# Attention scores as three single-pass products of rounded queries and keys and their rests

## The chip, the cores and the metric

The kernel runs on one NeuronCore of one Trainium2 chip. The metric is the device time of one execution in microseconds (us). The engines are TensorE (PE in the profile, PEld for its weight loads), VectorE (DVE), ScalarE (ACT), GpSimd (POOL) and SyncE (SP, which here issues most DMAs). Each runs its own queue of instructions in order, and they wait for each other by semaphores.

## What is computed

The reference is a backbone of two layers over 256 latent tokens and 256 context tokens, 1024 features wide. In each layer the normalised and modulated tokens go through one projection whose columns feed three mixers that stand beside each other: a state-space scan (SSD), attention with grouped heads, and a long convolution (Hyena). Their outputs go through one output projection, and a SwiGLU block follows. What matters here is the attention:

```
q = rope2d(rmsnorm(split_heads(proj[q columns], 8), q_norm_g)) * ATTN_SCALE
k = rope2d(rmsnorm(split_heads(proj[k columns], 2), k_norm_g))
s  = einsum('bqgrd,bkgd->bgrqk', q, k)         # 4 query heads to each of 2 key heads
pr = softmax(s)                                 # latent rows see context and latent keys
o  = einsum('bgrqk,bkgd->bqgrd', pr, v)
```

A head has 64 features. In the first layer context tokens are queries too, and see only the 256 context keys. In the last layer only the latent tokens are queries, and they see all 512 keys. All data is float32; the gains of queries and keys are eight times larger than drawn, so scores are large.

## The kernel before

All tokens stand as columns: h_hi and h_lo hold the normalised tokens as a float32r value (the rounded number, which PE multiplies in one pass) and a float32r rest. Weights come in pieces of 128x1024 through a ring of four buffers: SP loads w_raw, ACT rounds it to w_hi (round_w, line 1381), DVE subtracts to w_lo (split_w, line 1736), and PE forms w_hi*hi + w_hi*lo + w_lo*hi in PSUM (lines 684 to 686). A load of piece i waits until PE is done with piece i-4.

The order on each engine is written out by hand as a sequence of steps s, one for each weight piece of the input projection. PE's step s calls at_piece(s), multiplies half a piece, calls in_piece(s), and multiplies the other half. ACT and DVE walk through the same s in loops of their own. In layer 0 a step of PE has 512 tokens, in layer 1 from the Hyena columns on 256. Inside these steps the mixers' small work is spread:

- Steps 13 to 24: the scan's states. PE multiplies in in_piece (lines 982 and 988), DVE scales and adds (lines 2018 to 2030), and PE's next product waits for DVE.
- Steps 20 to 23: ACT scales the heads of token tile t = s - 20 in qk.
- Steps 21 to 24 (S_ROPE): DVE rotates tile t = s - 21 into hbuf (two buffers; lines 2069 to 2082). From tile 2 on it waits until PE has turned the tile two before. Tiles 2 and 3 are context and are only scaled (line 2078). In layer 1 these two have keys alone.
- Steps 23 to 26 (S_TURN): PE transposes tile t = s - 23 into PSUM bank 6 (512 columns of queries, line 960) and bank 7 (128 columns of keys, line 961), and ACT copies both to qkT (lines 1541 and 1542) and signals qkT_ready. PE waits for qkT_ready before it turns the next tile into the same banks.
- DVE's step 24 and 27 fold the Hyena input (line 2090), step 25 gates the scan (line 2095). Each even step has the convolutions (lines 1901 and 1905), each step one split_w.

The attention itself stands in the output stage. It goes over 16 pairs of heads in layer 0 (4 token tiles of 4 pairs) and 8 in layer 1. For pair i PE's scores(i) multiplies qkT of the two heads (partitions 0 to 63 and 64 to 127) with the keys into banks 4 and 5, for 512 keys in tiles 0 and 1 and 256 in tiles 2 and 3; DVE takes the row maxima (line 2161); ACT forms the exponentials (line 1561), after which these banks are free for the next pair; PE transposes the probabilities (line 1140), and ACT and DVE copy them; PE multiplies with the values (line 1159) and spreads the reciprocals of the sums (line 1164); DVE divides (lines 2186 and 2187). Between pairs PE does parts of the output projection (part_half), which DVE adds to the tokens.

The score products are float32 on both sides:

```
for j in range(2):
    if i > 0:
        p.after("probs_ready")
    row = slice(64 * j, 64 * j + 64)
    last = mm(ps[:, 4 + j, 0:(4 - t0) * P]..., qkT[row, t, b, :], qkT[row, t0:4, 4, :], start=True, stop=True)
p.sig(last, "scores")
```

Of the kernel before, what the change touches and what calls it, by code (L numbers as in the profile page):

```python
# [10 lines left out]
F32 = mybir.dt.float32  # L11
F32R = mybir.dt.float32r
BF16 = mybir.dt.bfloat16
ACT = mybir.ActivationFunctionType
ALU = mybir.AluOpType
AX_X = mybir.AxisListType.X

P = 128
# [62 lines left out]
S_SQUARES, S_ROOTS, S_ROPE, S_TURN = 18, 20, 21, 23  # L81
# [142 lines left out]
def backbone(nc, x, c, ctx_in, c_ctx, w_mod, b_mod, norm1_g, w_in, ssd_conv_w, ssd_conv_b, ssd_a_log,  # L224
# [3 lines left out]
    with ExitStack() as stack:  # L228
# [3 lines left out]
        def at(name, kb, shape, dt=F32):  # L232
            return nc.alloc_sbuf_tensor_at(name, [P] + shape, dt, offset=base + int(kb * KB))

        def sem(name):
# [55 lines left out]
        dsel = at("dsel", 207.6875, [16])  # L291
        hsqs, hbuf = at("hsqs", 112, [2, QKW]), at("hbuf", 112, [2, QKW])
        ropt = at("ropt", 117, [QKW])
        qkT = at("qkT", 132, [4, 5, P])


        t_filt, t_sum, t_diff = at("t_filt", 104, [2, D]), at("t_sum", 112, [2, 512]), at("t_diff", 116, [2, 512])
# [20 lines left out]
        halves = [at("v_even", 172, [4, 2, P]), at("v_odd", 176, [4, 2, P])]  # L318
        y_low, y_high = at("y_low", 34, [4, P]), at("y_high", 36, [4, P])
        y_odds = [at("y_odd0", 32, [4, P]), at("y_odd1", 38, [4, P])]  # L320
        rec = at("rec", 154, [P])
        hrs, ars = at("hrs", 180, [T]), at("ars", 182, [T])

        y_nat = at("y_nat", 16, [2, D])
# [3 lines left out]
        ps = stack.enter_context(nc.psum_tensor("ps", [P, 8, 512], F32))  # L328
# [24 lines left out]
            "g_psum", "gT_ready", "cum_rows", "decay_exp", "mt_ready", "y_head_done", "acc_read",  # L353
            "xw_ready", "state_psum", "yoff_psum", "y_gated", "y_rms", "y_normed",
            "feat_psum", "f_hi_ready", "feat_read", "ssd_lo",
            "qk_ready", "heads_squared", "head_ss", "heads_scaled", "heads_ready", "heads_transposed", "qkT_ready",
            "scores", "row_max", "probs_ready", "rec_ready", "turned_psum", "probT_act", "probT_dve", "pv_done", "o_ready",
            "att_sq", "att_summed", "att_rms", "att_normed", "att_hi", "att_ready", "part_half", "part_read", "tail_half", "tail_block",
            "vx_transposed", "vn_ready", "spec_psum", "yspec_ready", "conv_psum", "y_odd_ready", "yhy_part",
# [231 lines left out]
        def _(pe):  # L591
            mm, transpose = nc.tensor.matmul, nc.tensor.transpose
            p = Program(pe, "pe")
# [201 lines left out]
            for k in range(KD):  # L795
# [5 lines left out]
                for t in range(4):  # L801
                    last = transpose(ps[:, k % 4, t * P:(t + 1) * P], x_nat[:, t, k * P:(k + 1) * P], ident)
                p.sig(last, "x_transposed")
            pe.wait_ge(small_full, 16 * SMALL_LOADS)
            for i in range(DEPTH):
                transpose(ps[:, 6, i * NV:i * NV + NA], stag[0:NA, i, 0, :], ident[0:NA, 0:NA])
                last = transpose(ps[:, 6, i * NV + NA:(i + 1) * NV], stag[0:NB, i, 1, :], ident[0:NB, 0:NB])
            p.sig(last, "vec_transposed")
            p.after("x_rms")
            for t in range(4):  # L810
                last = mm(ps[:, STAT, t * P:(t + 1) * P], st4[:, t:t + 1].to_broadcast([P, P]), ident, start=True, stop=True)
            p.sig(last, "rms_psum")

            for l in range(DEPTH):
                n = tokens(l)
                tiles = n // P
# [35 lines left out]
                if l == 1:  # L852
# [4 lines left out]
                    for b, col, src in ((0, 0, t_sum1), (1, P, t_sum1), (2, 4 * P, t_diff1), (3, 3 * P, t_diff1), (7, 5 * P, t_sum1)):  # L857
                        for t in range(2):
                            last = mm(ps[:, b, :], c_fwd[:, t, col:col + P], src[:, t, :], start=(t == 0), stop=(t == 1))
# [36 lines left out]
                def at_piece(s):  # L896
# [54 lines left out]
                    if S_TURN <= s < S_TURN + 4:  # L951
                        t = s - S_TURN
                        if t == 0:
                            p.after("decay_exp", 2)
                        else:
                            p.after("qkT_ready")
                        p.after("heads_ready")
                        if t < tiles:
                            for b in range(4):
                                transpose(ps[:, 6, b * P:(b + 1) * P], hbuf[:, t % 2, b * P:(b + 1) * P], ident)  # L960
                        p.sig(transpose(ps[:, 7, 0:P], hbuf[:, t % 2, 512:QKW], ident), "heads_transposed")
                    if s == S_FEAT:
                        p.after("qkT_ready")
                        p.after("y_normed")
                        p.after("acc_read")
                        to_features(ysum, tiles, FEAT_BANK[l])
# [149 lines left out]
                def scores(i):  # L1116


                    t, b = i // 4, i % 4
                    t0 = 0 if t < 2 else 2  # L1120
                    for j in range(2):
                        if i > 0:
                            p.after("probs_ready")
                        row = slice(64 * j, 64 * j + 64)
                        last = mm(ps[:, 4 + j, 0:(4 - t0) * P].rearrange("p (t k) -> p t k", k=P), qkT[row, t, b, :],  # L1125
                                  qkT[row, t0:4, 4, :], start=True, stop=True)
                    p.sig(last, "scores")

                def turn_probs(i):
# [93 lines left out]
                for ch in range(4):  # L1223
                    i = g0 + PARTS + ch
# [473 lines left out]
        def _(dve):  # L1698
# [138 lines left out]
            for l in range(DEPTH):  # L1837
# [36 lines left out]
                for s in range(2, 32):  # L1874
# [177 lines left out]
                    if S_ROPE <= s < S_ROPE + 4:  # L2052
                        t = s - S_ROPE
                        p.after("heads_scaled")
                        if t == 0:
                            p.own("head_ss")
                        else:
                            p.own("heads_ready")
                        if t >= 2:
                            p.after("heads_transposed")  # L2060

                        parts = [(hbuf[:, t % 2, 512:QKW].rearrange("p (h e) -> p h e", e=HD), 512, QKW, 1)]
                        if t < tiles:
                            q4 = hbuf[:, t % 2, 0:512].rearrange("p (b j e) -> p j b e", j=2, e=HD)
                            parts += [(q4[:, j], 256 * j, 256 * j + 256, 0) for j in range(2)]
                        for dst, c0, c1, g in parts:
                            cnt = (c1 - c0) // HD
                            if t < 2:
                                p.link(TT(dst, heads(qk[:, t, c0:c1]), gcos[:, t, g:g + 1, :].to_broadcast([P, cnt, HD]), ALU.mult))
                                src = qk[:, t, c0:c1].rearrange("p (h a w d) -> p h a w d", a=2, w=2, d=16)  # L2070
                                tmp = ropt[:, c0:c1].rearrange("p (h a w d) -> p h a w d", a=2, w=2, d=16)
                                sine = gsin[:, t, g, :].rearrange("p (a w d) -> p a w d", w=2, d=16)
                                for w in range(2):
                                    for a in range(2):
                                        p.link(TT(tmp[:, :, a, w, :], src[:, :, a, 1 - w, :],
                                                  sine[:, a:a + 1, w, :].to_broadcast([P, cnt, 16]), ALU.mult))
                            else:
                                ins = TT(dst, heads(qk[:, t, c0:c1]), qkg[:, l, g:g + 1, :].to_broadcast([P, cnt, HD]), ALU.mult)
                        if t < 2:
                            p.settle()  # L2080
                            for dst, c0, c1, g in parts:
                                ins = TT(dst, dst, heads(ropt[:, c0:c1]), ALU.add)
                        p.sig(ins, "heads_ready")
                    if s in S_FOLD:
                        p.own("v_product")
                        v2 = 2 * S_FOLD.index(s)
                        v4 = hyv[:, v2:v2 + 2, 0:n].rearrange("p k (s t) -> p k s t", t=L)
                        for part, op in zip(halves, (ALU.add, ALU.subtract)):
                            for j in range(2):
                                ins = TT(part[:, v2 + j, 0:n // L, :], v4[:, j, :, 0:P], v4[:, j, :, L - 1:P - 1:-1], op)  # L2090
                        p.sig(ins, "hyv_ready")
# [318 lines left out]
```

## Time and profile before

| what | value |
|---|---|
| median of 3 runs | 1260.55 us (1259.12 to 1261.43) |
| profiled execution | 1259.23 us |
| its span, first to last instruction | 1257.4 us |
| mean granted clock of PE | 0.995 of full speed |
| busy share of DVE, ACT | 64%, 41% |
| DMA | 171.89 MB, 137 GB/s |

The span is the profile's own; the execution's time has 1.8 us more around it. Starts of instructions in rows are in us from the span's start. A busy share is the time in which at least one instruction of the engine was under way; PE's matmuls overlap, since one begins while the one before drains, so the time that one takes of PE is read from start to start.

### The profile page before, as it was taken

How to read it: one execution, taken by the hardware profiler on the slowest of the kernel's cores; microseconds unless marked ns; L12 is line 12 of the kernel's file. 1: busy time of each engine (PE TensorE's matmuls, PEld its weight loads, DVE VectorE, ACT ScalarE, POOL GpSimd, SP SyncE). 2: the span in 40 equal slices, each digit the busy share in tenths (PEclk: the TensorE clock that was granted, in tenths of full speed). 3: DMA queues.
4: the chain of work that ended last, by engine and by line, in shares of the span. 5: the costliest groups of instructions: out<-in, count | busy, mean ns of one | idle time of the engine just before them, and what ended most of it. 6: DMA issues, size and time to landing. Idle time of an engine off the chain costs nothing. (4 is left out here: it accounts for less than half of the span.)

```text
span 1257.4 us, 17502 instructions
## 1 busy us (share of the span) xinstructions
PE 1209.7 (96%) x7166; PEld 988.7 (79%) x7166; DVE 799.4 (64%) x1291; ACT 520.6 (41%) x903; POOL 1.7 (0%) x8
## 2 busy tenths in 40 slices
PE   6999999999999999999999999999988999999998
PEld 4666877777676778888887788678787778999997
DVE  5664357968766737767556565565689776555554
ACT  4352445451544432331123222456555455443444
POOL 0000000000000000000000000000000000000000
PEclk9999999999999999999999999999999999999999
DMA  9742343421011145555655444224334223655653
GB/s 340 230 134 99 108 144 104 165 84 51 18 34 51 56 167 179 184 201 187 192 193 194 160 166 163 80 67 134 87 98 118 68 52 117 189 182 184 184 176 126
DMA packets 132392, 171.89 MB, mean 137 GB/s; under 512 B 9268, under 2 KB 112342, under 8 KB 132312
## 3 DMA queue, kind: packets, MB, share of 16 engines
q1 hardware_dynamic: 131828, 170.58, 42.0%
q8 instruction: 57, 0.93, 0.3%
q10 hardware_dynamic: 484, 0.18, 0.1%
q14 instruction: 23, 0.19, 0.0%
HBM read 169.69 MB, written 1.05 MB: 136 GB/s over the span
## 5 line engine op out<-in xcount | busy, mean ns | idle before, releaser
L1736 DVE TENSOR_TENSOR w_lo<-w_raw,w_hi 128x1024 fp32r<-128x1024 f32 (+1 forms) x220 | 263.9, 1204 | 201.8 <-ACT w_hi L1381 200.4
L1381 ACT ACTIVATE w_hi<-w_raw 128x1024 fp32r<-128x1024 f32 (+1 forms) x220 | 228.3, 1042 | 381.0 <-DMA w_raw<-in_w_gu_dram 179.3
L684 PE MATMUL ps<-h_hi,w_hi 128*128 128x512 f32 (+1 forms) x896 | 309.9, 346 | 3.5 <-DVE qk L1924 1.6
L686 PE MATMUL ps<-h_hi,w_lo 128*128 128x512 f32 (+1 forms) x896 | 303.5, 339 | 0.0
L685 PE MATMUL ps<-h_lo,w_hi 128*128 128x512 f32 (+1 forms) x896 | 303.3, 338 | 0.0
L684 PE MATMUL ps<-f_hi,w_hi 128*128 128x512 f32 (+1 forms) x544 | 188.4, 346 | 5.7 <-DVE att_lo L2272 2.9
L684 PEld LDWEIGHTS ps<-h_hi,w_hi 128*128 128x128 f32 x896 | 170.3, 190 | 30.0 <-issue 11.3
L686 PEld LDWEIGHTS ps<-h_hi,w_lo 128*128 128x128 f32 x896 | 170.2, 190 | 18.7
L685 PEld LDWEIGHTS ps<-h_lo,w_hi 128*128 128x128 f32 x896 | 170.5, 190 | 17.5
L686 PE MATMUL ps<-f_hi,w_lo 128*128 128x512 f32 (+1 forms) x544 | 183.4, 337 | 0.0
L685 PE MATMUL ps<-f_lo,w_hi 128*128 128x512 f32 (+1 forms) x416 | 140.3, 337 | 0.0
L684 PEld LDWEIGHTS ps<-f_hi,w_hi 128*128 128x128 f32 x544 | 103.5, 190 | 22.7 <-issue 5.9
L686 PEld LDWEIGHTS ps<-f_hi,w_lo 128*128 128x128 f32 x544 | 103.6, 190 | 10.9
L685 PEld LDWEIGHTS ps<-f_lo,w_hi 128*128 128x128 f32 x416 | 79.4, 191 | 8.2 <-issue 0.5
L2327 DVE SCALAR_TENSOR_TENSOR m_acc<-m_odd,cact,m_acc 128x1024 f32<-128x1024 f32 x40 | 50.2, 1281 | 0.5
L2290 DVE TENSOR_TENSOR hidden<-gate,ps 128x1024 f32<-128x1024 f32 (+1 forms) x22 | 21.0, 953 | 43.0 <-PE ps L686 38.6
L1561 ACT ACTIVATE prob<-ps,sm 128x512 f32<-128x512 f32 (+1 forms) x48 | 29.1, 611 | 40.4 <-DVE sm L2161 37.9
L773 PE MATMUL ps<-h_hi,w_hi 128*128 128x512 f32 (+1 forms) x112 | 40.2, 369 | 3.7 <-DVE w_lo L1736 3.7
L1040 PE MATMUL ps<-w_hi,h_hi 128*128 128x512 f32 x96 | 40.8, 425 | 0.5 <-DVE xbc L1905 0.5
L774 PE MATMUL ps<-h_hi,w_lo 128*128 128x512 f32 (+1 forms) x112 | 39.8, 365 | 0.0
L2161 DVE TENSOR_REDUCE sm<-ps 128x1 f32<-128x512 f32 (+1 forms) x48 | 26.5, 594 | 20.4 <-PE ps L1125 20.4
L2327 DVE SCALAR_TENSOR_TENSOR m_acc<-m_even,cact,m_acc 128x1024 f32<-128x1024 f32 x30 | 37.7, 1283 | 0.6
(322 smaller groups left out, 1615.8 us busy)
## 6 DMA issues: line engine op xcount, KB each, us to landing
w_raw<-in_w_gu_dram SPq DMA_DIRECT2D x88, 512.0 KB, 3.6
w_raw<-in_w_in_dram SPq DMA_DIRECT2D x60, 512.0 KB, 3.8
w_raw<-in_w_down_dram SPq DMA_DIRECT2D x32, 512.0 KB, 3.5
m_even<-in_w_mod_dram SPq DMA_DIRECT2D x14, 1024.0 KB, 6.0
m_odd<-in_w_mod_dram SPq DMA_DIRECT2D x14, 1024.0 KB, 5.7
m_raw<-in_w_mod_dram SPq DMA_DIRECT2D x24, 512.0 KB, 5.3
m_first<-in_w_mod_dram SPq DMA_DIRECT2D x16, 512.0 KB, 10.6
w_raw<-in_w_out_dram SPq DMA_DIRECT2D x16, 512.0 KB, 3.4
```

The lines of the kernel that those rows point to most:

```text
L684: mm(o, w_hi[:, i % RING, w], hi[:, 0:n], start=first and k == 0, stop=False)
L685: mm(o, w_hi[:, i % RING, w], lo[:, 0:n], start=False, stop=False)
L686: last = mm(o, w_lo[:, i % RING, w], hi[:, 0:n], start=False, stop=final and k == nk - 1)
L773: mm(o, w_hi[:, s, w], hi, start=(half == 0 and k == 0), stop=False)
L774: mm(o, w_lo[:, s, w], hi, start=False, stop=False)
L1040: mm(o, h_hi[:, b, tok], w_hi[:, (i + half) % RING, w], start=(b == 0), stop=False)
L1381: A(w_hi[:, i % RING, w], w_raw[:, i % RING, w], ACT.Copy).then_inc(w_hi_done, 1)
L1561: p.sig(A(prob[:, i % 2, j, 0:keys], ps[:, 4 + j, 0:keys], ACT.Exp, bias=sm[:, 0, c:c + 1], accum_out=sm[:, 1, c:c + 1]), "probs_ready")
L1736: TT(w_lo[:, i % RING, w], w_raw[:, i % RING, w], w_hi[:, i % RING, w].bitcast(F32), ALU.subtract).then_inc(w_lo_done, 1)
L2161: p.sig(V.tensor_reduce(out=sm[:, 0, c:c + 1], in_=ps[:, 4 + j, 0:T if i // 4 < 2 else L], op=ALU.max, axis=AX_X, negate=True), "row_max")
L2290: TT(hidden[:, :, 0:n], gate[:, :, 0:n], ps[:, 2 * ((q + 1) % 2):2 * ((q + 1) % 2) + 2, 0:n], ALU.mult).then_inc(pair_free[(q + 1) % 2], 1)
L2327: ins = STT(out=acc, in0=src, scalar=by, in1=acc, op0=ALU.mult, op1=ALU.add)
```

## The change

The queries and keys in qkT are stored as float32r (ACT's copy rounds them). DVE subtracts the rounded values from what stands in PSUM and keeps the rests as float32r, q_lo and k_lo, at each of the steps 23 to 26. PE waits for these (qkT_lo) as well as for qkT_ready before it turns the next tile. The scores become the sum of three products: rounded by rounded, rounded queries by key rests, query rests by rounded keys. The product of the two rests is left out. The buffer of reciprocals, rec, moves to another address, since k_lo and q_lo take its place and that of buffers which are no longer read.

```
-        qkT = at("qkT", 132, [4, 5, P])
+        qkT = at("qkT", 132, [4, 5, P], F32R)
+        q_lo, k_lo = at("q_lo", 156, [4, 4, P], F32R), at("k_lo", 154, [4, P], F32R)
...
-        rec = at("rec", 154, [P])
+        rec = at("rec", 201.5, [P])
...
# PE, at_piece, S_TURN <= s < S_TURN + 4, t > 0; and at S_FEAT
                             p.after("qkT_ready")
+                            p.after("qkT_lo")
...
# PE, scores(i)
-                    for j in range(2):
-                        if i > 0:
-                            p.after("probs_ready")
-                        row = slice(64 * j, 64 * j + 64)
-                        last = mm(ps[:, 4 + j, 0:(4 - t0) * P].rearrange("p (t k) -> p t k", k=P), qkT[row, t, b, :],
-                                  qkT[row, t0:4, 4, :], start=True, stop=True)
+                    terms = ((qkT[:, t, b, :], qkT[:, t0:4, 4, :]), (qkT[:, t, b, :], k_lo[:, t0:4, :]), (q_lo[:, t, b, :], qkT[:, t0:4, 4, :]))
+                    for e, (queries, keys) in enumerate(terms):
+                        for j in range(2):
+                            if i > 0 and e == 0:
+                                p.after("probs_ready")
+                            row = slice(64 * j, 64 * j + 64)
+                            last = mm(ps[:, 4 + j, 0:(4 - t0) * P].rearrange("p (t k) -> p t k", k=P), queries[row], keys[row],
+                                      start=(e == 0), stop=(e == 2))
                     p.sig(last, "scores")
...
# DVE, step s, behind the rotation (S_ROPE) and ahead of S_FOLD and S_GATE
+                    if S_TURN <= s < S_TURN + 4:
+                        t = s - S_TURN
+                        p.after("qkT_ready")
+                        if t < tiles:
+                            TT(q_lo[:, t, :, :], ps[:, 6, :].rearrange("p (b n) -> p b n", b=4), qkT[:, t, 0:4, :].bitcast(F32), ALU.subtract)
+                        p.sig(TT(k_lo[:, t, :], ps[:, 7, 0:P], qkT[:, t, 4, :].bitcast(F32), ALU.subtract), "qkT_lo")
```

## Rows read from the trace of the kernel before

**Rows 1.** Busy times of the page: busy us (share of the span) x instructions.
```profile
PE 1209.7 (96%) x7166; PEld 988.7 (79%) x7166; DVE 799.4 (64%) x1291; ACT 520.6 (41%) x903; POOL 1.7 (0%) x8
```

**Rows 2.** Groups by shape: line, engine, shapes, count | busy us, mean ns | idle before.
```profile
L1125 PE MATMUL ps<-qkT 64*128 64x512 f32 x64 | 20.5, 641 | 1.6 <-ACT prob L1561 1.6
L1125 PE MATMUL ps<-qkT 64*128 64x256 f32 x32 | 6.8, 428 | 0.0
...
L2030 DVE TENSOR_TENSOR ysum<-ysum,ps 128x512 f32<-128x512 f32 x10 | 6.9, 687 | 0.3
L1940 DVE TENSOR_TENSOR ysum<-ysum,ps 128x128 f32<-128x128 f32 x8 | 2.3, 284 | 4.1 <-PE ps L892 4.0
```

**Rows 3.** Timeline of PE, one pair's scores: start us, us, engine, line, count.
```profile
340.14 0.70 PE L1125 MATMUL ps<-qkT 64*128 64x512 f32 x2
340.68 0.60 PE L1125 MATMUL ps<-qkT 64*128 64x512 f32 x2
341.20 1.09 PE L1159 MATMUL ps<-probT,v_nat 128*64 128x128 f32 x16
```

**Rows 4.** Timeline of PE, single-pass products of 512 columns.
```profile
171.22 0.50 PE L879 MATMUL ps<-csr,pick 40*128 40x512 f32 x2
171.66 0.60 PE L881 MATMUL ps<-maskb,identb 128*128 128x512 bf16 x2
...
313.52 0.40 PE L684 MATMUL ps<-f_hi,w_hi 128*128 128x512 f32 x1
...
317.61 0.39 PE L684 MATMUL ps<-f_hi,w_hi 128*128 128x512 f32 x1
```

**Rows 5.** Timeline of DVE, row maxima of pairs 2 and 4, layer 0.
```profile
327.40 1.27 DVE L2161 TENSOR_REDUCE sm<-ps 128x1 f32<-128x512 f32 x2
...
334.56 1.27 DVE L2161 TENSOR_REDUCE sm<-ps 128x1 f32<-128x512 f32 x2
```

**Rows 6.** Timeline of PE and DVE, layer 0, steps 23 to 25.
```profile
237.21 0.60 PE L960 MATMUL ps<-c_sq,hbuf 128*128 128x128 f32 x4
237.62 0.96 DVE L2078 TENSOR_TENSOR hbuf<-qk,qkg 128x128 f32<-128x128 f32 x3
...
241.64 0.70 DVE L2029 TENSOR_TENSOR ps<-ps,ecs 128x512 f32<-128x512 f32 x1 [0.31 <-PE ps L988]
...
244.99 0.75 DVE L2090 TENSOR_TENSOR v_even<-hyv 128x256 f32<-128x256 f32 x2
245.32 0.60 PE L960 MATMUL ps<-c_sq,hbuf 128*128 128x128 f32 x4
```

**Rows 7.** Timeline of PE and DVE, layer 1, steps 24 to 28.
```profile
945.28 0.63 PE L960 MATMUL ps<-c_sq,hbuf 128*128 128x128 f32 x4 [2.03 <-DVE hbuf L2082]
...
947.28 1.03 PE L988 MATMUL ps<-st,xbc 128*128 128x256 f32 x4
...
947.72 0.87 DVE L1901 SCALAR_TENSOR_TENSOR hyv<-ps,vecT,hyv 128x255 f32<-128x255 f32 x2
...
949.41 0.69 DVE L2029 TENSOR_TENSOR ps<-ps,ecs 128x512 f32<-128x512 f32 x1
949.58 0.27 PE L961 MATMUL ps<-c_sq,hbuf 128*128 128x128 f32 x1
...
952.08 0.49 DVE L2090 TENSOR_TENSOR v_even<-hyv 128x128 f32<-128x128 f32 x2
...
958.92 0.39 PE L684 MATMUL ps<-h_hi,w_hi 128*128 128x256 f32 x1 [0.34 <-DVE w_lo L1736]
```

**Rows 8.** Stretches: from:to us, length, busy of each engine, PE's clock, DMA share, GB/s.
```profile
246.00:1257.40 1011.40, 979.79 (x5852) 819.06 (x5850) 655.00 (x1011) 410.01 (x671) 0.75 (x2) 1.00 0.41 130
...
910.77:912.34 1.57, 0.00 (x1) 0.03 (x1) 1.49 (x5) 1.02 (x4) 0.00 (x0) 1.00 0.85 218
913.03:916.44 3.41, 3.41 (x15) 3.05 (x14) 0.96 (x2) 1.68 (x3) 0.00 (x0) 0.50 0.00 1
945.28:949.60 4.32, 4.32 (x34) 4.21 (x35) 4.25 (x9) 1.82 (x3) 0.00 (x0) 1.00 0.28 96
```

More of the change, by code:

```diff
@@ L355, in backbone @@
             "feat_psum", "f_hi_ready", "feat_read", "ssd_lo",
-            "qk_ready", "heads_squared", "head_ss", "heads_scaled", "heads_ready", "heads_transposed", "qkT_ready",
+            "qk_ready", "heads_squared", "head_ss", "heads_scaled", "heads_ready", "heads_transposed", "qkT_ready", "qkT_lo",
             "scores", "row_max", "probs_ready", "rec_ready", "turned_psum", "probT_act", "probT_dve", "pv_done", "o_ready",
@@ L963, in at_piece @@
                         p.after("qkT_ready")
+                        p.after("qkT_lo")
                         p.after("y_normed")
```

## The prediction

> **What bounds the kernel now.** I read the page's busy times first: TensorE (PE) has work in 96% of the span [rows 1], so a change counts where it lengthens or shortens the stretch between two pieces of PE's work, and nearly nowhere else. Then I looked for the two places that the change touches: the score matmuls (line 1125) in the groups by shape [rows 2] and in PE's timeline [rows 3], and the four steps in which PE turns the rotated heads (lines 960 and 961) and ScalarE (ACT) copies them to qkT, in the timelines of PE and VectorE (DVE) [rows 6, 7]. In the second place the reader is to see that DVE hardly pauses (0.31 us ahead of line 2029 is all the idle time that its rows carry), and in layer 1 PE already waits 2.03 us for DVE's rotation at 945.28 [rows 7].
>
> **The scores: what is saved.** There are 16 pairs of heads against 512 keys (64 records, four to a pair) and 8 against 256 (32 records) [rows 2]. A float32 product is two records. The reader is to see in [rows 3] that two records begin together at 340.14, the next two together at 340.68, and the next work (line 1159) at 341.20: the two heads lie in partitions 0 to 63 and 64 to 127 and run beside each other, and a pair takes 1.06 us. No single-pass product of 64 rows stands in the trace. The nearest row is line 879, float32r operands in two groups of 40 partitions, 512 columns: both begin within the one entry at 171.22, and the next line starts at 171.66, so such a pair, alone, takes 0.44 us [rows 4]. Single-pass products of 512 columns in a row come every 0.227 us (from 313.52 to 317.61 lie 18 of them, each on the full array) [rows 4]. The new order is product by product and head by head inside it, so the two heads of each product can still run together: 0.44 + 2 x 0.227 = 0.89 us, 0.17 less than 1.06. From both sides: if the two heads stay apart, six products take 0.44 + 5 x 0.227 = 1.57, 0.51 more than before; if they run together, 0.17 less. I take the second, since line 879 is the nearest in kind (two row groups, two banks, one pass) and shows it. With 256 keys I halve the saving to 0.08, an estimate by the columns. Sum: 16 x 0.17 + 8 x 0.08 = 3.4 us.
>
> Not all of it reaches PE's end. In layer 0 DVE goes into the row maxima of pairs 2 and 4 (327.40 and 334.56) without idle before them [rows 5]: there DVE's own work, the normalised Hyena features, is late and not the scores. I take off 2 x 0.17 and keep 3.0 us. Everywhere else the scores end either in PE's own queue or in a row maximum that waits for them. That the number of weight loads grows from four to six per pair I cost at nothing: a load lies beside the product before it, as between the records of 340.14 and 340.68; without that cover it is inside the 1.57 above.
>
> **The turned heads: what is added.** At each of the four steps DVE now subtracts qkT from the turned queries (128x512, out of PSUM) and the turned keys (128x128). The nearest rows are 687 ns and 284 ns (lines 2030 and 1940, PSUM operands of these shapes) [rows 2]: 0.97 us with queries, 0.28 us without (tiles 2 and 3 of layer 1). These come behind the rotation of the tile two further on in DVE's queue; the work behind them waits in turn: the convolutions, the splitting of weight pieces, the gate. And PE waits for them before it turns the next tile, since they read banks 6 and 7, which the next tile overwrites. This is the step that decides.
>
> Layer 0 [rows 6]. PE turns tile 1 at 237.21. DVE's rotation of tile 2 runs 237.62 + 0.96 = 238.58 (line 2078), and only then come the low parts of tile 0, done at 239.55: PE waits 2.34 us in which it now works. For tile 2: DVE's line 2029 at 241.64 waits for a PE product (line 988) of that same step, so it moves with PE by 2.34, not by DVE's 0.97; the rotation that ended at 244.99 then ends at 247.33, the low parts of tile 1 at 248.30. PE would come at 245.32 + 2.34 = 247.66 and waits 0.64 more. For tile 3 DVE has nothing to rotate ahead of the low parts, and I see no wait. Layer 0: 3.0 us.
>
> Layer 1 [rows 7]. The steps are half as long and DVE's queue as full. PE turns tile 1 at 945.28. DVE comes to the low parts of tile 0 behind lines 2030, the split, and 2078, at 947.72, and is done at 948.69: 3.41 us on top of the 2.03. Line 988 at 947.28 moves by 3.41 and ends at 951.72; DVE's line 2029, now at 949.41, waits for it and moves by 2.31. So the rotation of tile 3, done at 952.08, is done at 954.39 and the low parts of tile 1 at 955.36. PE would come at 949.58 + 3.41 = 952.99: 2.37 more. Tiles 2 and 3 have keys alone (0.28), no wait. Since PE is now further behind, its wait of 0.34 for a weight piece at 958.92 falls away. Layer 1: 3.41 + 2.37 - 0.34 = 5.4 us.
>
> Bounds: if DVE starts an instruction while the one before it still drains, a pair of low parts takes some 0.8 instead of 0.97, four times, so 0.7 us less; at the price of the convolution's instructions out of PSUM (0.87 for two of 255 columns at 947.72 [rows 7], so 0.87 for 512) it is 0.7 us more. I keep 8.4 us for both layers. The moved reciprocal buffer, q_lo and k_lo lie where the buffers before them have been read by then; I cost that at nothing, and no DMA is added or moved.
>
> **The clock.** PE's granted clock was 0.50 (1.2 GHz) from 913.03 to 916.44, shortly after PE had been idle from 910.77 to 912.34; it was 1.00 (2.4 GHz) from 945.28 to 949.60, after an idle 2.03 us [rows 7, 8]. The first new wait in layer 1 makes an idle of 2.03 + 3.41 = 5.4 us, longer than either. I take one such stretch there: PE does half of its work in it, 3.41 x 0.5 = 1.7 us. Bounds: none (0), and one behind each of the three longer waits (5.1).
> The Trainium skill says the same from its side ("TensorE: Matmul & The Clock Gate", Part 1): "the default state is throttled, and activity releases the throttle". The trace agrees once and disagrees once, as the two rows show. [...]
>
> **Sum.** -3.0 + 8.4 + 1.7 = +7.1 us on the profiled execution's 1259.23, 1266.3. The runs' median is 1.3 us higher, 1260.55, so 1267.7 us.
>
> **Rivals.**
> 1. The waits are absorbed; not slower. While PE waits, the loads, ACT's rounding and DVE's splitting go on, so that PE finds more weight pieces ready and loses later waits. PE is idle 1011.40 - 979.79 = 31.6 us from 246 to the end [rows 8], more than 8.4 us. If it takes all of them back and no clock is lost, the saving stands alone: 1257.5; from 5.4 us taken back on it is no longer slower. Against it: the one wait for a split piece that lies close behind is the 0.34 already counted, only four pieces fit in the ring, and DVE, which does the splitting, is the engine that is late. 9%.
> 2. The heads don't run together: +0.51 x 16 + 0.26 x 8 = 10.2 instead of -3.0, so +20.3: 1280.9. For it: line 879 is one pair, not three in a row; against it: the four float32 records also come as two pairs in a row. 5%.
> 3. The saving gets lost in the softmax chain (ACT's exponentials and DVE's maxima end last): +8.4 + 1.7 = 10.1: 1270.7. For it are the two pairs in [rows 5]; against it the rest, where the maxima wait for scores. 10%.
> 4. The clock falls behind all three longer waits: -3.0 + 8.4 + 5.1 = 10.5: 1271.1. 13%.
> That leaves 63% for the forecast, with one stretch or none (1266.0).
>
> **How the numbers follow.** The forecast's own range is 1264 to 1270; rivals 3 and 4 lie above and half of rival 1, where a part is absorbed, below it. The range 1261.5 to 1273.5 leaves out the serial heads and the case of full absorption. A measurement of this kernel can tell 0.2%, 2.5 us, from no change. Slower by more: forecast, 2, 3 and 4, less a tenth of the forecast in which waits turn out 3 us shorter and the clock holds: 0.84. Within: that tenth, and half of rival 1: 0.11. Faster: the rest of rival 1: 0.05.
>
> **What would show it.** In the profile after: the score pairs at 0.9 us with both heads' records beginning together (1.5 or more means rival 2); PE idle before line 960 ended by the new DVE subtraction, some 2.3 and 0.6 us in layer 0, 5.4 and 2.4 us in layer 1; the subtractions at about 0.69 and 0.28 us; the granted clock at 0.50 once between some 945 and 965. The prediction is wrong if PE finds the low parts ready at these steps, or if PE's idle time behind them shrinks by what they cost.

## The result, and the profile after

The kernel after takes 1267.67 us (median of 4 runs, 1267.04 to 1268.63), the kernel before 1260.8 (median of 4): the ratio is 1.0063 (95% interval 1.0049 to 1.0076), 6.9 us slower, against +7.1 forecast. The profiled executions, from which the terms below are read, lie 8.1 us apart: 1267.32 us with a span of 1265.5, against 1259.23 and 1257.4.

PE's busy time hardly moves, as the page of the kernel after (its span is 1265.5 us) shows beside [rows 1]: PE loses 1.5 us of busy time, while DVE gains 5.7 us for its 14 subtractions.

```profile
PE 1208.2 (95%) x7214; PEld 993.4 (79%) x7214; DVE 805.1 (64%) x1305; ACT 520.3 (41%) x903; POOL 1.8 (0%) x8
```

The groups by shape of the kernel after (busy us, mean ns, idle before) answer to [rows 2]. The scores are six records to a pair in place of four, of 496 to 389 ns in place of 641. New is the idle time ahead of line 962 (960 before): 8.7 us. For 5.5 us of it the trace names DVE's k_lo (line 2094) as what ended the wait, and 2.9 us stand under "issue", where it names nothing.

```profile
L1130 PE MATMUL ps<-qkT 64*128 64x512 f32 x32 | 10.1, 496 | 2.2 <-ACT prob L1566 2.2
L1130 PE MATMUL ps<-k_lo,qkT 64*128 64x512 f32 x32 | 7.9, 404 | 0.0
...
L1130 PE MATMUL ps<-qkT,q_lo 64*128 64x512 f32 x32 | 7.6, 389 | 0.0
...
L962 PE MATMUL ps<-c_sq,hbuf 128*128 128x128 f32 x24 | 4.2, 301 | 8.7 <-DVE k_lo L2094 5.5 <-issue 2.9 <-DVE hbuf L2087 0.3
...
L2093 DVE TENSOR_TENSOR q_lo<-ps,qkT 128x512 fp32r<-128x512 f32 x6 | 4.1, 687 | 0.0
```

PE's timeline of the same pair as in [rows 3]: each entry is one product, with both heads beginning within it. From 344.78 to the next work at 345.68 the pair takes 0.90 us, against 1.06 before and 0.89 forecast.

```profile
344.78 0.50 PE L1130 MATMUL ps<-qkT 64*128 64x512 f32 x2
345.12 0.40 PE L1130 MATMUL ps<-k_lo,qkT 64*128 64x512 f32 x2
345.35 0.40 PE L1130 MATMUL ps<-qkT,q_lo 64*128 64x512 f32 x2
345.68 1.09 PE L1164 MATMUL ps<-probT,v_nat 128*64 128x128 f32 x16
```

The timeline of PE and DVE in layer 0, steps 24 and 25, stands against [rows 6]. PE turns tile 1 at 239.61, right behind k_lo's 239.22 + 0.28. The products of line 687 then take 0.63 in place of 0.39 us, and DVE waits 3.77 us for PE at line 2034. Tile 2 is turned at 250.36, again behind k_lo.

```profile
238.62 0.69 DVE L2093 TENSOR_TENSOR q_lo<-ps,qkT 128x512 fp32r<-128x512 f32 x1
239.22 0.28 DVE L2094 TENSOR_TENSOR k_lo<-ps,qkT 128x128 fp32r<-128x128 f32 x1
239.61 0.63 PE L962 MATMUL ps<-c_sq,hbuf 128*128 128x128 f32 x4 [2.11 <-issue]
...
240.81 0.63 PE L687 MATMUL ps<-h_hi,w_lo 128*128 128x512 f32 x1
...
244.29 0.40 PE L687 MATMUL ps<-h_hi,w_lo 128*128 128x512 f32 x1
244.53 1.02 PE L991 MATMUL ps<-st,xbc 128*128 128x256 f32 x4
...
246.03 0.70 DVE L2034 TENSOR_TENSOR ps<-ps,ecs 128x512 f32<-128x512 f32 x1 [3.77 <-PE ps L991]
...
250.36 0.63 PE L962 MATMUL ps<-c_sq,hbuf 128*128 128x128 f32 x4 [0.82 <-issue]
```

The same in layer 1 against [rows 7]. The rotation that PE waited for before the change ends at 947.87 + 0.96 (line 2087); now four more DVE lines and both rests stand between it and PE's start at 952.40.

```profile
947.87 0.96 DVE L2087 TENSOR_TENSOR hbuf<-hbuf,ropt 128x128 f32<-128x128 f32 x3
...
951.42 0.69 DVE L2093 TENSOR_TENSOR q_lo<-ps,qkT 128x512 fp32r<-128x512 f32 x1
952.02 0.28 DVE L2094 TENSOR_TENSOR k_lo<-ps,qkT 128x128 fp32r<-128x128 f32 x1
952.40 1.09 PE L962 MATMUL ps<-c_sq,hbuf 128*128 128x128 f32 x4 [5.46 <-DVE k_lo L2094]
...
957.77 0.70 DVE L2034 TENSOR_TENSOR ps<-ps,ecs 128x512 f32<-128x512 f32 x1 [3.78 <-PE ps L991]
...
961.43 0.31 PE L963 MATMUL ps<-c_sq,hbuf 128*128 128x128 f32 x1 [2.33 <-issue]
...
978.21 0.63 PE L1095 MATMUL ps<-c_sq,v_even 128*128 128x128 f32 x4 [1.11 <-DVE f_lo L1747]
```

Stretches of the kernel after (us from:to, length, busy of PE, PEld, DVE, ACT and POOL, PE's granted clock, DMA share, GB/s): the clock stood at 0.50 (1.2 GHz) behind the first wait of layer 0 and, in layer 1, from 950.40 on, when PE was still in its first wait (to 952.40). Near 982 to 985, where the kernel before has its own stretch at half clock, it stood at 1.00.

```profile
240.43:243.85 3.42, 3.42 (x10) 2.65 (x9) 1.79 (x3) 1.75 (x3) 0.00 (x0) 0.50 0.04 14
...
950.40:957.23 6.83, 4.83 (x20) 4.68 (x21) 3.56 (x8) 1.71 (x3) 0.00 (x0) 0.50 0.00 0
...
981.70:989.00 7.30, 7.30 (x47) 5.81 (x46) 7.04 (x13) 0.20 (x1) 0.00 (x0) 1.00 0.22 72
```

The kernel before at that place:

```profile
981.30:984.71 3.41, 3.41 (x19) 3.41 (x18) 1.12 (x2) 1.06 (x1) 0.00 (x0) 0.50 0.02 6
```

For the terms, PE's matmuls other than the scores were paired in program order, and each start before was subtracted from the one after. This offset is +0.14 ahead of layer 0's tile 1 and +2.40 at it, +4.02 behind the half-clock stretch, +5.04 at tile 2, +5.06 ahead of layer 0's attention and +3.72 behind it, +3.70 ahead of layer 1's tile 1 and +7.12 at it, +9.36 behind the half-clock stretch, +11.85 at tile 2, +10.9 at 967, +9.4 at 985, +9.2 at 989 and +8.1 from the end of layer 1's attention on.

### The profile page after: what moved, and what is told of

Same layout as the page of the kernel before. It is cut to its first block and busy times, and to the rows that moved or that the text cites. A ratio compares the mean times of both kernels' runs of the same rounds, so it can differ in the third digit from the quotient of the medians.

```text
span 1265.5 us, 17614 instructions
## 1 busy us (share of the span) xinstructions
PE 1208.2 (95%) x7214; PEld 993.4 (79%) x7214; DVE 805.1 (64%) x1305; ACT 520.3 (41%) x903; POOL 1.8 (0%) x8
## 5 line engine op out<-in xcount | busy, mean ns | idle before, releaser
L685 PEld LDWEIGHTS ps<-h_hi,w_hi 128*128 128x128 f32 x896 | 171.3, 191 | 29.5 <-issue 11.2
```

Of the source, the lines that this page charges most:

```text
L685: mm(o, w_hi[:, i % RING, w], hi[:, 0:n], start=first and k == 0, stop=False)
```

## The experiments

Theory A was that the products save some 2.5 us, and that PE's waits for the rests, with the half clock behind two of them, cost the rest. Each later group of kernels ran beside the kernel before on one chip, so the difference to that is what counts. The last column gives the starts of half-clock stretches between 100 and 1240 us in the profiled execution. That is one execution and need not be typical: it is the slowest of twelve for rests on GpSimd, the slowest of four for head by head, and the fastest of eight for filled waits.

| kernel | us | before beside it | difference | ratio, 95% | half clock at |
|---|---|---|---|---|---|
| the kernel before | 1260.80 | | | | 913, 981 |
| the change | 1267.67 | 1260.80 | +6.9 | 1.0049 to 1.0076 | 240, 916, 950 |
| scores only | 1256.60 | 1258.75 | -2.2 | 0.9973 to 0.9995 | 979 |
| rests only | 1268.24 | 1258.75 | +9.5 | 1.0066 to 1.0095 | 240, 950 |
| rests first | 1257.34 | 1258.75 | -1.4 | 0.9984 to 1.0003 | 945, 983 |
| rests on GpSimd | 1256.92 | 1258.75 | -1.8 | 0.9971 to 0.9993 | 901, 949 |
| head by head | 1268.30 | 1260.17 | +8.1 | 1.0050 to 1.0076 | 243, 919, 953 |
| filled waits | 1265.22 | 1260.17 | +5.1 | 1.0028 to 1.0058 | none |
| rests on DVE, no wait | 1258.60 | 1260.17 | -1.6 | 0.9976 to 0.9997 | 944, 981 |
| GpSimd and filling | 1255.21 | 1260.17 | -5.0 | 0.9955 to 0.9980 | none |
| before with filling | 1259.01 | 1258.32 | +0.7 | 0.9986 to 1.0011 | 913 |
| the change again | 1269.53 | 1258.32 | +11.2 | 1.0066 to 1.0102 | 242, 952, 962 |

### The two halves of the change: scores only, rests only

```
# scores only: no rests, no qkT_lo
-  terms = ((qkT.., qkT..), (qkT.., k_lo..), (q_lo.., qkT..))
+  terms = ((qkT[:, t, b, :], qkT[:, t0:4, 4, :]),) * 3
```

> Left out of the computation: the rests. The scores are three single-pass products, all three of rounded queries and rounded keys, so the score instructions are the change's in number, order and shape, but VectorE subtracts nothing and TensorE waits for nothing new. Theory A (the products save a little, the waits cost more): a pair against 512 keys takes 0.90 us in place of 1.06, 256 keys 0.55 in place of 0.63; 1.3 us saved in layer 0's attention and 1.2 in layer 1's, so 2.5 us below the kernel before, about 1258.2. Theory C (what the change costs is the clock alone, and the products take part in it): the granted clock falls where the change's fell, near 240 and 950 us, and the time is above 1260. Theory D (the saving of the products is lost in the softmax chain): within 0.5 us of the kernel before, 1260.3 to 1261.3.

Measured: 2.2 us less than before, as theory A has it. Theory C's stretches near 240 and 950 us did not come, and theory D's half microsecond lies just outside the interval (0.6 to 3.4 less). The offsets to the profile of before fall by 1.3 over layer 0's attention and by 1.1 over layer 1's. PE's timeline, the same pair (from 340.49 to 341.38, 0.89 us):

```profile
340.49 0.97 PE L1128 MATMUL ps<-qkT 64*128 64x512 f32 x6
341.38 0.88 PE L1162 MATMUL ps<-probT,v_nat 128*64 128x128 f32 x12
```

```
# rests only: rests and waits of the change, scores as before, on rounded values
+  mm(.., qkT[row, t, b, :].bitcast(F32), qkT[row, t0:4, 4, :].bitcast(F32), start=True, stop=True)
```

> Left out of the scores: both products with rests. VectorE forms the rests and TensorE waits for them as in the change, but the scores are one float32 product of the rounded values, with the instructions of the kernel before. Theory A (the waits are the cost): four TensorE idles before the turned tiles as in the change, together about 9 us more than before, and the stretches at half clock behind them; 2.5 us above the change, about 1270.2 (1269 to 1272). Theory D (the three products themselves cost): the time falls below the change's 1267.7.

Measured: 9.5 us more than before: theory A, and not D. Its groups show the same idle time as the change's (8.7 us ahead of line 962), with the score records of the kernel before:

```profile
L1128 PE MATMUL ps<-qkT 64*128 64x512 f32 x64 | 20.5, 641 | 1.6 <-ACT prob L1564 1.6
...
L962 PE MATMUL ps<-c_sq,hbuf 128*128 128x128 f32 x24 | 4.2, 302 | 8.7 <-DVE k_lo L2092 5.5 <-issue 3.0 <-DVE hbuf L2085 0.3
```

The halves add up: -2.2 + 9.5 = +7.3 beside +6.9 for the whole.

### Wait or work: rests first, rests on DVE without the wait, rests on GpSimd

```
# rests first: DVE, step s, the same four lines right behind the convolutions (lines 1906, 1910)
+  if S_TURN <= s < S_TURN + 4: .. TT(q_lo..) .. p.sig(TT(k_lo..), "qkT_lo")
   if S_HEAD < s <= S_HEAD + HEADS:
```

> The change whole, with VectorE's subtractions moved to the front of its step, right behind the convolution and ahead of the scan's states, the split and the rotation; the added work of VectorE is the same 6.6 us. Theory A (it is the place in VectorE's queue that makes TensorE wait): in layer 0 no wait for the rests and no half-clock stretch near 240 us; in layer 1 about 1.3 us of wait left at tile 1 and little at tile 2; 1259 to 1261.5. Theory B (VectorE is the bound in these steps, so its added work costs wherever it stands): the waits come at other instructions (the scan's states, the rotated heads) and the time is the change's within 1.5 us, 1266 to 1269.

Measured: 1.4 us less than before (the interval reaches to 0.4 more). With all of DVE's added work in it, the kernel no longer loses anything. (That work is 5.7 us of busy time, 805.1 against 799.4 on the pages of the change and of the kernel before, and not the 6.6 of the expectation.) In layer 0 no wait for the rests is left. DVE's timeline in layer 1 shows why: the rests come right behind the rotation's last line and ahead of line 2040, the split and the next tile's scaling. PE's idle ahead of tile 1 is 2.79 us in place of 5.46.

```profile
942.17 0.96 DVE L2093 TENSOR_TENSOR hbuf<-hbuf,ropt 128x128 f32<-128x128 f32 x3
943.05 0.69 DVE L1941 TENSOR_TENSOR q_lo<-ps,qkT 128x512 fp32r<-128x512 f32 x1
943.65 0.28 DVE L1942 TENSOR_TENSOR k_lo<-ps,qkT 128x128 fp32r<-128x128 f32 x1
943.85 0.69 DVE L2040 TENSOR_TENSOR ps<-ps,ecs 128x512 f32<-128x512 f32 x1
```

The next kernel leaves the subtractions where the change has them and takes away what makes PE wait:

```
# ACT, beside its rounding copy of banks 6 and 7
+  A(q_raw[:, 3 - t, :, :], ps[:, 6, :]..., ACT.Copy)
+  A(k_raw[:, t, :], ps[:, 7, 0:P], ACT.Copy)
# DVE, at the change's place
-  TT(q_lo[:, t, :, :], ps[:, 6, :]..., ..)
+  TT(q_lo[:, 3 - t, :, :], q_raw[:, 3 - t, :, :], ..)
# PE: no qkT_lo at the turns, instead ahead of scores(0)
+  p.after("qkT_lo", 4)
```

> VectorE forms the rests at the very place in its queue where the change has them, but out of the second copy that ScalarE writes to SBUF, so that TensorE does not wait for them before it turns the next tile, only ahead of the first scores. VectorE's work is the change's in number and shape. Theory A (TensorE's wait at the turned tiles is the cost): no idle time for rests; what is behind the subtractions in VectorE's queue may be late by up to 1 us here and there; from 2.5 us below to 1 us above the kernel before. Theory B (VectorE's added work at this place is the cost, through the convolutions, the splits and the gate behind it): 5 us or more above the kernel before.

Measured: 1.6 us less than before. DVE does the same work at the same place in its queue, and the kernel still comes out ahead. The stretches ahead of and behind tile 1 in layer 1: PE idle for 2.03 us as before the change, then half clock, which the kernel before did not have behind its own 2.03 [rows 7, 8].

```profile
940.50:942.53 2.03, 0.00 (x1) 0.04 (x1) 2.00 (x10) 1.97 (x3) 0.00 (x0) 1.00 0.37 75
943.65:947.06 3.41, 3.41 (x14) 3.05 (x13) 3.38 (x8) 2.02 (x5) 0.00 (x0) 0.50 0.00 0
```

Theory B falls with these two. It is PE's wait for rests that come late in DVE's queue that costs, not the 5.7 us of work. The same with GpSimd as the engine that subtracts:

```
# GpSimd, in place of DVE
+  pool.wait_ge(S["qkT_ready"], 4 * l + t + 1)
+  nc.gpsimd.tensor_tensor(q_lo[:, 3 - t, :, :], q_raw[:, 3 - t, :, :], .., ALU.subtract)
+  nc.gpsimd.tensor_tensor(k_lo[:, t, :], k_raw[:, t, :], .., ALU.subtract).then_inc(S["qkT_lo"], 1)
```

> The change's computation with the rests taken off both TensorE's and VectorE's queues: ScalarE copies the turned heads a second time, unrounded, GpSimd subtracts from this copy in SBUF, and TensorE waits for the rests only ahead of the first scores. ScalarE has about 0.5 to 0.9 us more at each of the steps, and TensorE still waits for both copies before it turns the next tile. Theory A: the waits for rests vanish, the saving of the scores stays: 1258 to 1259.5, a little faster than the kernel before. Theory B (the added work costs on any engine): the second copies of ScalarE hold up its rounding of weights, and the time is 1262 or more.

Measured: 1.8 us less than before. PE's idle at layer 1's tile 1 is 2.65 us in place of 2.03. ACT's second copies are not the reason, since the kernel with rests on DVE and no wait has them too, with 2.03. DVE's timeline shows it: beside GpSimd's subtractions the split took 1.57 us in place of 1.22, and the first line of the rotation 0.55 in place of 0.28, together the 0.62.

```profile
942.70 1.57 DVE L1748 TENSOR_TENSOR w_lo<-w_raw,w_hi 128x1024 fp32r<-128x1024 f32 x1
943.15 1.44 POOL L594 TENSOR_TENSOR k_lo<-k_raw,qkT 128x128 fp32r<-128x128 f32 x1
944.19 0.55 DVE L2081 TENSOR_TENSOR hbuf<-qk,gcos 128x128 f32<-128x128 f32 x1
```

The trace of the later kernel with GpSimd and filling has the same two at 1.57 and 0.54 us. GpSimd's subtraction is slow itself, as its group shows:

```profile
L593 POOL TENSOR_TENSOR q_lo<-q_raw,qkT 128x512 fp32r<-128x512 f32 x6 | 13.7, 2277 | 523.3 <-ACT qkT L1554 523.3
```

A mean of 2277 ns (1290 to 4357) stands against DVE's 687 for the same shape, 3.3 times as long. The Trainium skill ("GPSIMD Engine Reference", 4.1 Engine selection) sends elementwise work on a tile to VectorE, since GpSimd is about twice as slow with two inputs. The trace agrees on the direction; here the ratio runs from 1.9 to 6.3. The slower engine does as well in this kernel because nothing waits for the rests until the attention.

### The order of the products: head by head

```
-  for e, (queries, keys) in enumerate(terms):
-      for j in range(2):
+  for j in range(2):
+      for e, (queries, keys) in enumerate(terms):
```

> The change with the order of the six score products turned round in the program: all three of the first head, then all three of the second. In the trace of the kernel before, whose program also goes head by head, the second head's first record began with the first head's first one and ahead of its second (340.14 and 340.68 us). Theory A (TensorE starts a product of the other row group past one that its own row group holds up, also for single-pass products that add up in one bank): a pair against 512 keys stays at 0.90 us, and the time is the change's, 7 us above the kernel before (within 1 us). Theory D (the saving hangs on the order in the program): a pair takes 1.3 us or more, and the time is 7 to 10 us above the change.

Measured: 8.1 us more than before, the change's own +6.9 within the intervals, and a pair takes 0.91 us (346.63 to 347.54). In the program the first head's products with k_lo and q_lo stand ahead of the second head's first product. In PE's timeline both heads begin each product together all the same (x2 in each entry):

```profile
346.63 0.50 PE L1130 MATMUL ps<-qkT 64*128 64x512 f32 x2
346.97 0.40 PE L1130 MATMUL ps<-k_lo,qkT 64*128 64x512 f32 x2
347.20 0.40 PE L1130 MATMUL ps<-qkT,q_lo 64*128 64x512 f32 x2
347.54 0.33 PE L1164 MATMUL ps<-probT,v_nat 128*64 128x128 f32 x2
```

### The clock: waits filled with work

```
# the change, PE, layer 1, ahead of the waits for tiles 1 and 2
+  for _ in range(((0, 0, 0, 0), (0, 5, 2, 0))[l][t]):
+      mm(ps[:, 4, :], ident, xT[:, 0, :], start=True, stop=True)
```

> The change with products that nobody reads put ahead of two waits of layer 1: five float32 products of 512 columns (some 0.85 us each, an estimate from two records of 0.43) before tile 1 is turned, two before tile 2, so that TensorE works through most of the 5.46 and 2.33 us in which it was idle. Nothing waits for them. Theory A with the clock as an own term (half speed comes of the idle time): the granted clock stays 1.00 from 950 to 957 us, the two turns keep their places to 0.5 us, the time falls by 2.2 us to about 4.7 us above the kernel before. Theory C2 (the half-speed stretch has nothing to do with these idles): the clock falls as before, and the time is the change's, 7 us above.

Measured: 5.1 us more than before, near the 4.7 expected. The filling (line 958) leaves PE idle for 1.15 and 0.61 us. The waits themselves keep their size: from offset +0.86 ahead of tile 1 to +4.28 at it, 3.42 as in the change, and 2.49 more at tile 2.

```profile
943.95 4.46 PE L958 MATMUL ps<-xT,c_sq 128*128 128x512 f32 x10
949.56 0.63 PE L964 MATMUL ps<-c_sq,hbuf 128*128 128x128 f32 x4 [1.15 <-issue]
...
953.86 1.88 PE L958 MATMUL ps<-xT,c_sq 128*128 128x512 f32 x4
956.36 0.30 PE L965 MATMUL ps<-c_sq,hbuf 128*128 128x128 f32 x1 [0.61 <-issue]
```

The clock stood at 1.00 through the stretches behind both. It also did through layer 0's, where nothing was filled and PE idled for 2.12 us, as in the change:

```profile
949.60:956.50 6.90, 6.29 (x39) 4.90 (x40) 5.28 (x12) 1.71 (x3) 0.00 (x0) 1.00 0.17 40
239.70:249.00 9.30, 8.42 (x50) 6.17 (x51) 7.07 (x13) 2.18 (x4) 0.00 (x0) 1.00 0.12 43
```

So this execution is at full speed everywhere between 100 and 1240 us, and it is the fastest of its eight (1262.64; the slowest took 1269.45). How much of the drop in the median is layer 1's filling can't be told from it alone. The other executions did not all keep the clock: each run carries its mean granted clock over the span, and that goes from 0.998 down to 0.991 in these eight. Its mean is 0.9949, against 0.9917 for head by head on the same chip, so the filling goes with less half clock, and does not rule it out.

Put on the kernel with GpSimd's rests, the filling has less to fill:

```
# the kernel with rests on GpSimd
+  for _ in range(((0, 0, 0, 0), (0, 2, 0, 0))[l][t]): mm(ps[:, 4, :], ident, xT[:, 0, :], start=True, stop=True)
```

> The kernel with ScalarE's second copy and GpSimd's subtractions (no wait for rests), with two float32 products of 512 columns that nobody reads ahead of the turn of tile 1 in layer 1, where TensorE was idle for 2.65 us and ran at half clock from 948.9 to 952.3 us. Theory A with the clock as an own term: no half-clock stretch there, 1 to 2 us less than without the filling, 3 to 4 us below the kernel before. Theory C2 (idle time does not bring the half speed here): a stretch comes all the same, there or some us further on, and the time is 1.5 to 2.5 us below the kernel before, as without the filling.

Measured: 5.0 us less than before, more than expected, and the fastest kernel of this study: it beats the kernel before and the change. Its stretches, across the filled wait and behind it:

```profile
940.24:943.04 2.80, 1.88 (x6) 0.60 (x5) 2.77 (x14) 1.97 (x3) 0.00 (x0) 1.00 0.51 132
943.04:949.80 6.76, 6.76 (x54) 6.65 (x55) 6.66 (x12) 2.81 (x7) 2.29 (x3) 1.00 0.23 53
```

Its trace has no stretch at 913 or 981 either, so the next kernel asks whether filling alone gains there:

```
# the kernel before
+  for _ in range(((0, 0, 0, 0), (0, 2, 0, 0))[l][t]): mm(ps[:, 4, :], ident, xT[:, 0, :], start=True, stop=True)
```

> The kernel before, with nothing of the change, and with the two float32 products that nobody reads ahead of the turn of tile 1 in layer 1, where TensorE was idle for 2.03 us. It tells how much of what the kernel with GpSimd's subtractions and the filling gained has nothing to do with the scores. Theory A (the filling is worth something only where an idle is followed by half speed, and before had none at this place): within 1 us of the kernel before. Theory E (the filling wards off half speed later too: the trace with the filling had no half-clock stretch at 913 and 981 us either, where before has two): 2 to 3 us below the kernel before.

Measured: no difference (0.9986 to 1.0011). Its trace has the stretch at 913 and not the one at 981:

```profile
913.44:916.85 3.41, 3.41 (x16) 3.13 (x14) 1.17 (x3) 1.91 (x3) 0.00 (x0) 0.50 0.01 5
981.00:985.00 4.00, 3.34 (x29) 3.34 (x30) 2.04 (x4) 1.06 (x1) 0.00 (x0) 1.00 0.21 58
```

Theory E falls, since its 2 to 3 us less lie outside the interval (at most 1.8 less). That the filling gains only where an idle is followed by half speed is what is left, argued and not shown.

GpSimd's kernel gained some 3 us by it (-1.8 to -5.0, on two chips, with intervals that overlap), where one stretch is worth 1.6 to 1.7. The mean granted clocks account for most of this: 0.9951 with the filling against 0.9933 for the kernel before beside it, but 0.9942 against 0.9945 without the filling. The share below full clock, times the span, estimates what half clock cost a run; it is an upper estimate, since a stretch that falls into a wait costs less. With it taken off each run, the means are 2.2 and 2.3 us below the kernel before, with and without the filling.

### The change a second time

> The change itself once more, for a second profile. Layer 0's idle of 2.1 us at tile 1 was followed by half speed in three traces of kernels with this wait and not in a fourth. Theory A (the idle makes half speed possible there, and whether it comes differs between executions): the wait of 2.1 us is there again, the stretch at 240 us may or may not be; the time is 5.5 to 7.5 us above the kernel before. Theory C (the stretch is a fixed part of the change): the stretch is at 240 us again, and the time is 6.5 to 7.5 us above.

Measured: 11.2 us more than before, outside what either theory gave, on another chip. The wait (2.11 us) and the stretch behind it in layer 0 were there again. A further stretch at half clock came in layer 1, at 962, right behind tile 2's wait, and one of 6.8 us at 23 us of the span, ahead of all that the change touches:

```profile
241.74:245.16 3.42, 3.42 (x11) 2.94 (x12) 2.61 (x4) 2.02 (x4) 0.00 (x0) 0.50 0.26 93
951.72:958.54 6.82, 5.86 (x24) 5.54 (x25) 2.70 (x8) 1.71 (x3) 0.00 (x0) 0.50 0.00 0
961.96:965.37 3.41, 3.36 (x16) 3.39 (x17) 3.29 (x8) 0.28 (x1) 0.00 (x0) 0.50 0.26 92
```

That is the case of the prediction's rival 4, half clock behind all three longer waits, in this execution. So what the change costs is 7 to 11 us, depending on how many stretches at half clock an execution meets; the two intervals overlap from 1.0066 to 1.0076. The runs' clocks separate the two parts. By the estimate above, half clock cost these six executions 12.7 us on average and the kernel before beside them 7.5. With it taken off, the change is 5.2 us slower here, head by head (the same work) 5.7, and rests only 8.3. The prediction's sum without its clock term is +5.4, and its waits alone are +8.4. The waits and the scores are the steady part of the cost, and the clock is the part that varies.

## Why the prediction came out, step by step

| step | predicted, us | profiled executions, us |
|---|---|---|
| layer 0, waits at tiles 1 and 2 | +2.34, +0.64 | +2.27, +1.0 |
| layer 1, waits at tiles 1 and 2 | +3.41, +2.37 | +3.42, +2.50 |
| given back behind them | -0.34 | -0.45, -0.47 |
| scores | -3.0 | -2.4 |
| half clock | +1.7 | +1.6 (layer 0), +2.2 (layer 1), -1.6 (981 us) |
| sum | +7.1 | +8.1 (spans: +8.1) |

The deciding step held: that the rests stand behind the rotation in DVE's queue and that PE's next turn waits for both. The large waits came within 0.13 us. The four waits less what was given back sum to 8.4 and 8.3, but two misses cancel in that: the waits were 0.4 us larger than forecast in sum, and 0.6 us more was given back. Rests only, rests first and the two kernels without the wait show that this is the cause, and not only that the sum fits. Rival 1, the waits absorbed, had a mechanism that was real but small: 0.92 us was given back, at the split piece (0.45) and at line 1095 (1.11 us idle in place of 1.46, part of 0.47), not 5.4 or more. Rival 2 falls with the pair's 0.90 us.

Terms that were mis-sized:

- Layer 0's second wait, 0.64 against 1.0. The step took DVE's line 2029 to move with PE's product. That product ends at 244.53 + 1.02 = 245.55 and DVE begins at 246.03, 0.48 later; before, 0.11 lay between (240.51 + 1.02 = 241.53, and 241.64). The trace does not say what the other 0.37 us is. Where the clock stayed at 1.00 (filled waits), the wait was 1.02, so it isn't the clock.
- The scores, -3.0 against -2.4. The pair with 512 keys was right to 0.01 us. In layer 0 1.66 was to be kept and 1.3 was, in layer 1 1.36 and 1.1. Scores only gives 2.4 in its offsets, with no wait for rests in it. So some of rival 3 is true: part of the 0.17 and 0.08 per pair is lost on the way to PE's end, more than the two pairs that had been taken off. In layer 0 the offset falls at six of the eight pairs with 512 keys (by 0.14 to 0.17), which is the number forecast, but at only five of the eight with 256 (by 0.08 to 0.09).
- The clock. One stretch was forecast, in layer 1, at 1.7; that one cost 2.2. The stretch behind layer 0's wait of 2.3 us was in rival 4 and not in the forecast, since 2.03 us of idle in layer 1 had been followed by full speed [rows 7, 8]. Nor was it that one of before's own stretches, at 981 us, would be absent. The sum was near because these two cancel; this is luck and no reading of the profile. The Trainium skill ("TensorE: Matmul & The Clock Gate", Part 1) has it that the throttle is the resting state and activity lifts it. The filled waits agree as far as they go. The length of a short idle does not settle it in these traces: one of 2.1 us in layer 0 was followed by half clock in four of them and by full clock in a fifth.

The forecast of 1267.7 against 1267.67 is therefore closer than its terms.

## What to carry to other kernels

Before adding work to an engine, look for who waits for its result and what stands ahead of it in that engine's queue: 5.7 us of VectorE work cost 9.5 us at the end of a step, where TensorE waited for it. At the front of the step, or behind a second copy that freed the PSUM banks, the same work left the kernel within 1 us of the one with the scores alone (-1.4 and -1.6 against -2.2). A cheaper product is worth what is left when the preparation of its operands waits nowhere, so give the preparation a deadline just ahead of its use and not one at the next reuse of a buffer. Where an engine idles shortly and the clock may fall, count stretches at half speed in the traces of both kernels, and compare the mean granted clocks of their runs, before reading differences of 2 us out of one profile.

## What the hardware did that was not expected

TensorE ran products of two row groups out of the order in which the kernel's source has them. In the kernel written head by head, the second head's first product began 0.01 us behind the first head's first (346.635 and 346.645) and ahead of the first head's second (346.970), which stands before it in the source. So it was with the float32 records of the kernel before [rows 3], where the two heads' first records also begin together. The Trainium skill ("TensorE: Matmul & The Clock Gate", Part 3, The mechanism) states that matmuls start and end in program order, "strict FIFO, no reordering". The measurement differs for two row groups, and decides here, if the compiled queue keeps the order of the source. No trace lists that queue; the traces do have lines 685 to 687, which use the full array, in the order of the source.

The same idle time was followed by either clock. PE's 2.03 us ahead of layer 1's tile 1 had full clock behind it in the kernel before, and half clock, from 1.1 us after its end, in the kernel with rests on DVE and no wait. Stretches at half clock between 100 and 1240 us numbered from none to three in the traces of this study, at 1.4 to 2.6 us each, and where one falls moves between kernels that don't differ there.

DVE ran slower beside GpSimd in some of its instructions. In both kernels with rests on GpSimd the rotation's three last adds for one tile of layer 0 took 2.20 us in place of 0.96 and one split 2.32 in place of 1.22, each time beside a subtraction of GpSimd; in the kernel with rests on DVE and no wait no split took more than 1.23.
